# The logit products of an attention stage as 128-row and 64-row matmuls, and the order of its banks

### What does this kernel compute?

```python
qg = q.reshape(B, T, N_KV_HEADS, GROUP, HEAD_DIM)
logits = jnp.einsum('btngd,btknd->btngk', qg, k_sel).astype(jnp.float32) * (HEAD_DIM ** -0.5)
logits = logits + bias
logits = jnp.where(valid[:, :, None, None, :], logits, -jnp.inf)
p = jax.nn.softmax(logits, axis=-1)
o = jnp.einsum('btngk,btknd->btngd', p, v_sel)
```

### What does the change do?

The store of the queries puts the heads of the second side with the low part in partitions 0 to 63 and the high part in 64 to 127. The first matmul of each piece stays (128 rows of queries against `kh`). The second takes only the 64 rows with the high part of the query against the 64 rows of `kl`: rows 0 to 63 for the first side, 64 to 127 for the second, each with its own position in the array; the product of low part and low part is no longer computed. The two sides of a piece are now done together: banks for both are taken, then two matmuls with `kh`, then two with `kl`. VectorE's order follows, piece by piece with both sides in turn, and both row maxima are reduced at the end of the pair.

```diff
-                                head = j + 4 * side
+                                head = j + 4 * side
+                                to = slice(64 * (part_no ^ side), 64 * (part_no ^ side) + 64)
@@ jobs
-        ujobs += [("L", p, side, a, k) for side in range(sides(p)) for a, k in bank_pieces(i)]
+        ujobs += [("L", p, side, a, k) for a, k in bank_pieces(i) for side in range(sides(p))]
@@ VectorE
-                for side in range(sides(p)):
-                    head, b = (j + 4 * side if p else 0), (2 * p + side) % 4
-                    m = 0
-                    for a, k in bank_pieces(i):
+                m = [0, 0]
+                for a, k in bank_pieces(i):
+                    for side in range(sides(p)):
+                        head, b = (j + 4 * side if p else 0), (2 * p + side) % 4
...
                         last.then_inc(dve_u, 1)
-                    dr()
-                    V.tensor_reduce(nm[:, b:b + 1], mx[:, b, 0:m], AX.X, ALU.max, negate=True).then_inc(nm_ready, 1)
+                dr()
+                for side in range(sides(p)):
+                    b = (2 * p + side) % 4
+                    V.tensor_reduce(nm[:, b:b + 1], mx[:, b, 0:m[side]], AX.X, ALU.max, negate=True).then_inc(nm_ready, 1)
@@ TensorE
-                for side in range(2):
-                    q = qt[:, s, j + 4 * side, :]
-                    for a, k in bank_pieces(i):
-                        u = take_u(("L", p, side, a, k))
-                        T.matmul(u[:, 0:k], q, kh[:, side, a:a + k], start=True, stop=False)
-                        T.matmul(u[:, 0:k], q, kl[:, side, a:a + k], start=False, stop=True).then_inc(pe_u, 1)
+                for a, k in bank_pieces(i):
+                    us = [take_u(("L", p, side, a, k)) for side in range(2)]
+                    for side in range(2):
+                        T.matmul(us[side][:, 0:k], qt[:, s, j + 4 * side, :], kh[:, side, a:a + k], start=True, stop=False)
+                    for side in range(2):
+                        rows = slice(64 * side, 64 * side + 64)
+                        T.matmul(us[side][:, 0:k], qt[rows, s, j + 4 * side, :], kl[rows, side, a:a + k], start=False, stop=True,
+                                 tile_position=(64 * side, 0)).then_inc(pe_u, 1)
```

More of the change, by code:

```diff
@@ L1532, in _ @@
                             last = V.tensor_tensor_reduce(out=L[:, b, x0:x1], in0=u[:, x0 - a:x1 - a], in1=in1,
-                                                          scale=1.0, scalar=3 * NEG, op0=ALU.add, op1=ALU.max, accum_out=mx[:, b, m:m + 1])
-                            m += 1
+                                                          scale=1.0, scalar=3 * NEG, op0=ALU.add, op1=ALU.max, accum_out=mx[:, b, m[side]:m[side] + 1])
+                            m[side] += 1
                         last.then_inc(dve_u, 1)
-                    dr()
-                    V.tensor_reduce(nm[:, b:b + 1], mx[:, b, 0:m], AX.X, ALU.max, negate=True).then_inc(nm_ready, 1)
+                dr()
+                for side in range(sides(p)):
+                    b = (2 * p + side) % 4
+                    V.tensor_reduce(nm[:, b:b + 1], mx[:, b, 0:m[side]], AX.X, ALU.max, negate=True).then_inc(nm_ready, 1)
                 if p == 0:
```

### What did one profiled run look like?

One profiled execution on the slowest core, in us unless ns is written; L12 is line 12 of the kernel. 1 busy time (PEld: TensorE's weight loads), 2 busy tenths in 40 slices (PEclk: granted clock), 3 DMA queues, 4 the chain that ended last, 5 costly groups with the idle time before them and its releaser, 6 DMA issues. The chain is left out here.

```text
span 1778.0 us, 28489 instructions
## 1 busy us (share of the span) xinstructions
PE 1519.6 (85%) x10637; PEld 1298.0 (73%) x10637; DVE 1042.7 (59%) x2135; ACT 722.2 (41%) x1302; POOL 487.1 (27%) x334
## 2 busy tenths in 40 slices
PE   5888999928979789999279999999999987549998
PEld 5786999927978669999257777776766765438886
DVE  2434999838988879898514444445544555343432
ACT  4445322224222252222124555556565654445431
POOL 2120333601434703355231011011223233141321
PEclk9999999969999899999668999999999998869999
DMA  7722442140346501232363034311121122294542
GB/s 241 223 74 48 101 120 74 47 86 30 90 136 224 162 1 49 68 103 68 113 179 85 21 90 109 70 40 33 44 67 42 53 67 66 75 228 143 167 149 98
DMA packets 183119, 172.72 MB, mean 97 GB/s; under 512 B 58974, under 2 KB 155366, under 8 KB 182462
## 3 DMA queue, kind: packets, MB, share of 16 engines
q1 hardware_dynamic: 180286, 165.14, 32.9%
q10 hardware_dynamic: 1672, 3.67, 1.3%
q0 software_dynamic: 1024, 2.10, 0.4%
HBM read 109.35 MB, written 58.19 MB: 94 GB/s over the span
## 5 line engine op out<-in xcount | busy, mean ns | idle before, releaser
L762 PE MATMUL psum<-xh,wh 128*128 128x384 f32 (+1 forms) x1040 | 343.1, 330 | 17.5 <-DMA xl<-d_xl 14.7
L762 PE MATMUL psum<-xh,wl 128*128 128x384 f32 (+1 forms) x1040 | 340.4, 327 | 0.0
L762 PE MATMUL psum<-xl,wh 128*128 128x384 f32 (+1 forms) x1040 | 340.3, 327 | 0.0
L1352 ACT ACTIVATE pts<-psT 128x512 f32<-128x512 f32 (+1 forms) x302 | 167.0, 572 | 264.7 <-PE psT L1653 242.6
L1532 DVE CUSTOM_DVE_ANT_0 L<-psU,mask 128x512 f32<-128x512 f32 (+3 forms) x260 | 143.5, 593 | 118.8 <-PE psU L1647 116.8
L762 PEld LDWEIGHTS psum<-xh,wh 128*128 128x128 f32 x1040 | 196.6, 189 | 19.8 <-issue 17.2
L1669 PE MATMUL psO<-pts,vs 128*64 128x128 f32 x2176 | 181.4, 288 | 26.9 <-ACT pts L1352 26.8
L762 PEld LDWEIGHTS psum<-xl,wh 128*128 128x128 f32 x1040 | 196.7, 189 | 0.0
L762 PEld LDWEIGHTS psum<-xh,wl 128*128 128x128 f32 x1040 | 196.5, 189 | 0.0
L893 DVE TENSOR_SCALAR_CACHE_REDUCE hit<-scores,T 128x1792 bf16<-128x1792 f32 (+8 forms) x120 | 184.6, 1539 | 11.7 <-issue 0.9
L1653 PE MATMUL psT<-cst,L 128*128 128x128 f32 x1105 | 171.3, 284 | 13.3 <-ACT L L1380 12.1
(11 more groups left out here) (268 smaller groups left out, 2624.9 us busy)
## 6 DMA issues: line engine op xcount, KB each, us to landing
wst<-in_w_in SPq DMA_DIRECT2D x28, 512.0 KB
wst<-in_w_in SPq DMA_DIRECT2D x32, 256.0 KB
qt<-d_q SPq DMA_DIRECT2D x16, 512.0 KB, 4.0
xst<-in_x_prompt SPq DMA_DIRECT2D x15, 512.0 KB, 3.8
xr<-in_x_prompt SPq DMA_DIRECT2D x15, 512.0 KB, 4.7
out_y_prompt<-fin SPq DMA_DIRECT2D x15, 512.0 KB, 2.9
gate<-d_ga SPq DMA_DIRECT2D x17, 256.0 KB, 4.3
d_mix<-mix SPq DMA_DIRECT2D x17, 256.0 KB, 2.2
```

The lines of the kernel that those rows point to most:

```text
L762: last = nc.tensor.matmul(u[:, 0:k * P], a[:, w % 2, cc, :], x[:, s0:s0 + k, cc, :], start=(cc == 0 and e == 0), stop=(cc == KC - 1 and e ...
L1352: A.activation(out, src, ACT.Copy).then_inc(act_pt, 1)
```

### How long did it take before?

| what | value |
|---|---|
| median of 3 runs | 1781.35 us |
| the profiled execution's own time | 1779.65 us |
| its span | 1778.0 us |
| granted TensorE clock, mean | 0.936 |
| TensorE busy | 1519.6 us (85%) |
| VectorE busy | 1042.7 us (59%) |
| ScalarE busy | 722.2 us (41%) |
| GpSimd busy | 487.1 us (27%) |
| attention stage, by the rows of its lines | about 960 to 1550 us of the span |

### Faster or slower?

The kernel now needs 2.0% more time.

The kernel with the change takes 1815.57 us (median; 1814.86 to 1820.46), the kernel before in the same comparison 1782.01 us. The ratio is 1.0198, with a 95% interval of 1.0179 to 1.0217: 2% slower, about 34 us. The profiled execution's span is 1813.6 us, 35.6 more than before, at nearly the same mean granted clock (0.933 and 0.936).

A forecast was written before the change was run, and what follows sets the result against it. TensorE was taken to bound the attention stage, with VectorE setting the pace in logit bursts needing more than four banks. Losing 11 us in wide tiles, gaining 4 and 1 elsewhere, gave 6 us slower: 1787 us, range 1775 to 1796.

The forecast's parts named there:

- VectorE sets the pace once more than four banks are needed: Logit bursts with three or four pieces: TensorE waits for VectorE's banks, 0.62 us each; about 0.35 us lost a pair, 11 us.
- The two low-key products run side by side: Logit bursts: the two low-key products of a piece overlap in the array, called likely from small tiles 0.037 us apart.
- That takes one matmul in four away, 0.24 us a piece: Logit bursts on TensorE: overlapping low-key products save one matmul of four, at most 37 us over 160 pieces.
- Two-piece tiles gain 3 to 4 us, the narrowest 1: Four two-piece tiles gain up to 0.48 us a pair, some waiting for the exponential; narrowest tiles, bound through ScalarE, 1 us.
- The evidence of the convolution's small tiles, 0.037 us apart: Trace rows of small tiles in other array parts, following each other every 0.037 us, cited for the low-key products overlapping.
- The way to the other side (1772 us): Attention bursts: VectorE's pace binds less, wide pairs break even, narrower ones gain fully; ends at 1772 us; chance of faster 0.13.

### Why the prediction missed

The change makes the kernel 34 us slower (ratio 1.0198, 1.0179 to 1.0217), and the main cause is in two parts. (A piece is up to 512 keys of two heads, the two sides, with a PSUM bank for each; a burst is the run of logit matmuls of one pair of query tile and two heads, with one to four pieces.) Every change between a 128-row and a 64-row matmul costs TensorE 0.19 us, and the new order has two in each piece of keys: with the low-key products put back to 128 rows and all else kept, the kernel took 1797.0 us, 18.6 less. The other part is that the two sides of a piece are done together: with 128-row products and one side finished before the next, it took 1783.6 us, 13.4 less again. The last 4 us (ratio 1.0021, 1.0008 to 1.0034) come with what else was reordered. By the ratios to the kernel before, each from its own comparison (1.0198, 1.0100, 1.0021), the parts are about 17, 14 and 4 us. The first holds more than the changes themselves: 39 us of the changed kernel's attention stage ran at a granted clock of 0.5 (1.2 GHz), 24 us with the low-key products put back and 25 before. By an estimate from these numbers that is up to 7 us.

The forecast was 1787 us, 6 slower, in a range of 1775 to 1796. Point by point:

- *VectorE sets the pace once more than four banks are needed.* Right, and it was why the direction came out right. The forecast had reckoned 4.5 us for a four-piece burst (4.12 before), 3.3 for a three-piece one (2.9), and 11 us lost in these tiles. In the changed kernel the bursts took 5.05 and about 3.8 us and grew by 14.7 + 10.5 = 25 us in sum. VectorE's pace was as forecast, but the changes of kind stood in its way: it started 1.31 us after the first matmul and not 1.12, and the last piece took 1.06 us and not 0.8. With paired 128-row products VectorE started after 1.11 us, the bursts took 4.80 and 3.58 us, and they grew by 8.5 + 6.4 = 15 us.
- *The two low-key products run side by side.* Right. They start within 3 ns of each other, and the pair ends 0.50 us after its start; a single 64-row matmul behind a 128-row one took 0.49.
- *That takes one matmul in four away, 0.24 us a piece.* This is the step that failed. It took a matmul's time to be the same whatever stands before it. In the kernel before, the weight loads inside a burst began about 0.23 us ahead of their matmuls, while the one before was running. Where a 64-row matmul follows a 128-row one or the other way round, the load begins only with its own matmul. A kernel in which every matmul follows one of the other kind showed starts 0.42 us apart in place of 0.235, in both directions, and took 1898.4 us (ratio 1.0678), part of it by the clock (97 us of its attention stage at a granted clock of 0.5, 25 in the kernel before). Two such changes cost 0.38 us a piece, so that it takes 0.94 - 0.235 + 0.38 = 1.09 us, 0.15 more than before instead of 0.24 less (0.06 more for the first piece of a burst, which took 1.03 before).
- *Two-piece tiles gain 3 to 4 us, the narrowest 1.* This followed from that step and fell with it: a 1,024-key burst takes 2.15 us for 1.94, and the bursts of these eight tiles grew by 3.6 + 1.7 = 5.3 us in sum.
- *The evidence of the convolution's small tiles, 0.037 us apart.* They do overlap: single starts show groups of four within 20 ns, the next four about 0.12 us after the first four. The average of 0.037 us can't show that by itself, since at 0.235 us for 512 columns their 73 columns would take 0.033 us one after another (an estimate). And they stand 56 or 112 in a row, all of one shape, and so say nothing of what a change of shape costs. The trace of the kernel before had rows that do: between its value products, which use the array in two halves by columns, and its transposes, which use all of it, each change costs 0.15 us (0.59 us from group to group, where the matmuls of a group take 0.44).
- *The way to the other side (1772 us).* It rested on the same 0.24 us and did not happen.

The Trainium skill, TensorEngine Tiling (Array Packing), section Key Properties, states that changing the tiling mode, not just the tile, drains TensorE. The traces agree that a change costs time: the 0.19 us comes at each change of kind, and inside the bursts it is gone when all products have 64 rows, where six matmuls a piece took about the time of three (a two-piece burst of 1.60 us). The same page of the Trainium skill, section PSUM Bottleneck, says that tiling speeds up TensorE but not the emptying of PSUM. That agrees too: with all products at 64 rows VectorE still took a bank every 0.61 us (0.62 before), four-piece bursts took 4.7 us, hardly less than the 4.80 of paired 128-row products, and TensorE waited 32.9 us for VectorE in the attention stage, with paired 128-row products 15.1.

The kernel with all products at 64 rows (it leaves out the product of the query's low part with the high keys) took 1805.5 us (ratio 1.0136, 1.0109 to 1.0163), 8.5 more than the one with paired 128-row products, although its bursts were 7 us shorter in sum. The time between its bursts was 12.8 us longer. At most 3 us of that, by estimate, is the clock (30 us of the stage at a granted clock of 0.5, 24 in the other); why the rest was lost is open.

### What carries over to other kernels?

Before packing small matmuls side by side, count the changes between full-array and packed matmuls that the order brings, and price each (here 0.19 us, nearly the 0.235 us of a 512-column matmul). One packed pair between two full ones loses. Packed matmuls in a row did shorten the bursts that TensorE alone sets (1.60 us for 1.94), but no kernel here with packed logits was faster than the one before. Look in the trace at hand first: the value products and transposes of this kernel already showed that a change in how the array is divided has a price (0.15 us). Then look at who empties the banks: an order that fills two banks together delivers the first one later and asks for two at once, and where the emptying engine sets the pace the two together cost 13 us here.

### What did the runs show of the hardware?

- A change between 128-row and 64-row matmuls cost 0.19 us in either direction, for matmuls of 512 columns at a granted clock of 1.0; the first weight load behind the change starts with its matmul instead of about 0.23 us ahead of it.
- Two 64-row matmuls of 512 columns in the two halves of the array start 3 ns apart and cost the time of one: in a row of such pairs, the pairs start 0.23 us apart.
- A change between value products in two column halves (128 rows by 64 columns) and transposes on the full array cost 0.15 us in either direction, at 128 columns streamed and a granted clock of 1.0.
- Where two banks were asked for at once, taking the second one matmul later made the kernel about 6 us faster (1791.0 for 1797.0 us), and TensorE's waits for VectorE from 960 to 1550 us fell from 15.1 to 4.6 us.
